# Mixer stage of a two-layer diffusion backbone: a query/key unit projected between the gates, square roots moved behind the fourth attention item, two convolutions on GpSimd

### What is the reference?

```python
def mix_ab(h, w_in, q_g, k_g, rpb, conv_w, conv_b, w_r, b_r, w_i, b_i, lam, w_out, past):
    proj = h @ w_in
    q, k, v, xb, gb = jnp.split(proj, [...], axis=-1)
    q = rms_norm(q.reshape(bsz, t, NA_HEADS, HEAD_DIM), q_g) * (HEAD_DIM ** -0.5)
    k = rms_norm(k.reshape(bsz, t, NA_HEADS, HEAD_DIM), k_g)
    o = context_attention(q, k, v)        # or neighbourhood_attention, with cached keys and a bias
    y_b, hl_f, hl_b = rglru_bidir(xb, gb, conv_w, conv_b, w_r, b_r, w_i, b_i, lam, h0_f, h0_b)
    return jnp.concatenate([o.reshape(bsz, t, NA_WIDTH), y_b], axis=-1) @ w_out

def rglru_coeffs(xc, w_r, b_r, w_i, b_i, lam):      # xc: a 4-tap depthwise convolution of xb
    r = jax.nn.sigmoid(block_diag_linear(xc, w_r, b_r))
    i = jax.nn.sigmoid(block_diag_linear(xc, w_i, b_i))
    log_a = LRU_C * r * jax.nn.log_sigmoid(lam)
    a = jnp.exp(log_a)
    u = jnp.sqrt(-jnp.expm1(2.0 * log_a)) * (i * xc)
    return a, u                                     # then h = a * h + u forwards and backwards, y_b = (h_f + h_b) * gelu(gb)
```

### Which lines change?

Unit 1 of queries and keys is projected between gates 5 to 7, and its second half behind them; unit 5 between gates 10 to 14; unit 6 ahead of the second group of items. The projection of the third block of xb moves from ahead of attention into FILL, and the fill pieces become four or eight matmuls long. ScalarE takes the four square roots behind item 3 and not ahead of attention. The convolutions of the third and fourth block go from VectorE, which read PSUM, to GpSimd, from a copy in SBUF that VectorE makes; there each tap is a multiplication into a scratch tile and an addition. The square of unit 4 goes to VectorE. VectorE's order is changed to match.

```diff
--- before.py
+++ after.py
@@ -86,19 +86,22 @@
 GATE_PP = [0, 2, 0, 1, 0, 1, 0, 1, 2, 0, 1, 0, 1, 0, 1, 0]
 GELU_N = (2, 4, 5, 6)
 
-CONV0, CONV1 = (0, 7, 14, 22), (7, 14, 22, 30)
-
-QK_PP = (3, 0, 3, 3, 3, 3, 3, 3)
-
-FILL = {1: [("ss", 2)], 3: [("q", 3, 0, 6)], 4: [("q", 3, 6, 8), ("k", 3, 0, 4)], 5: [("k", 3, 4, 8)], 8: [("ss", 3)],
-        10: [("xb", 0)], 11: [("xb", 1)],
-        18: [("q", 4, 0, 6)], 19: [("q", 4, 6, 8), ("k", 4, 0, 4)], 20: [("k", 4, 4, 8)], 23: [("ss", 4)],
-        25: [("q", 5, 0, 6)], 26: [("q", 5, 6, 8), ("k", 5, 0, 4)], 27: [("k", 5, 4, 8)],
-        28: [("q", 6, 0, 6)], 29: [("q", 6, 6, 8), ("k", 6, 0, 4)], 30: [("k", 6, 4, 8)], 33: [("ss", 6)],
-        34: [("q", 7, 0, 6)], 35: [("q", 7, 6, 8), ("k", 7, 0, 4)], 36: [("k", 7, 4, 8)], 39: [("ss", 7)],
-        43: [("ada", 3)], 47: [("ada", 4)], 51: [("ada", 5)]}
-
-NORMS_AT = {2: 2, 9: 3, 24: 4, 34: 6, 40: 7}
+CONV0, CONV1 = (0, 7, 14, 25), (7, 14, 25, 36)
+
+V_PS = (4, 5, 4, 5, 0, 1, 0, 1)
+
+QK_PP = (3, 2, 3, 3, 3, 3, 3, 3)
+
+FILL = {1: [("ss", 2)], 2: [("q", 3, 0, 8), ("k", 3, 0, 8)], 6: [("ss", 3)],
+        8: [("xb", 2, 0, 0, 4)], 9: [("xb", 2, 0, 4, 8)], 10: [("xb", 2, 1, 0, 4)], 11: [("xb", 2, 1, 4, 8)],
+        14: [("xb", 3, 0, 0, 4)], 15: [("xb", 3, 0, 4, 8)], 16: [("xb", 3, 1, 0, 4)], 17: [("xb", 3, 1, 4, 8)],
+        20: [("q", 4, 0, 4)], 21: [("q", 4, 4, 8)], 22: [("k", 4, 0, 4)], 23: [("k", 4, 4, 8)], 26: [("ss", 4)],
+        29: [("ss", 6)], 31: [("q", 7, 0, 4)], 32: [("q", 7, 4, 8)], 33: [("k", 7, 0, 4)], 34: [("k", 7, 4, 8)],
+        37: [("ss", 7)], 43: [("ada", 3)], 46: [("ada", 4)], 49: [("ada", 5)]}
+
+ADA_PS = {(0, 11): 4, (0, 14): 5}
+
+NORMS_AT = {3: 2, 7: 3, 30: 6, 38: 7}
 
 
...
@@ -475,14 +478,18 @@
                     elif t == 1:
                         ss(nb, 6 + d)
 
-        def xb(j, t):
+        def xb(j, t, k0=0, k1=8):
             use = ("in", "S0" if j < 2 else "S1")
             filled(use)
             if j == 2:
-                q.wait_ge(s_sig, 8)
+                q.wait_ge(s_qrs, 7)
             if j == 3:
-                q.wait_ge(s_qrs, 7)
-            mm8(PS[(0, 2, 2, 6)[j] + t], slab(use), slice((j % 2) * 128, (j % 2) * 128 + 128), t, s_xbm)
+                q.wait_ge(s_xf, 1)
+            w, c0 = slab(use), (j % 2) * 128
+            for k in range(k0, k1):
+                ins = e.matmul(PS[(0, 2, 6, 6)[j] + t], w[:, k, c0:c0 + 128], H[:, k, tk(t)], start=k == 0, stop=k == 7)
+            if k1 == 8:
+                ins.then_inc(s_xbm, 1)
 
...
@@ -502,10 +509,10 @@
                 q.wait_ge(s_xup, 15 + tt % 2 if tt < 2 else 16)
                 q.wait_ge(s_vf, tt - 1)
                 if tt >= 4:
-                    q.wait_ge(s_sig, 2)
+                    q.wait_ge(s_sig, 7)
             w = slab(("in", "V"))
             for k in range(k0, k1):
-                ins = e.matmul(PS[4 + tt % 2], H[:, k, tt * 128:(tt + 1) * 128], w[:, k, :], start=k == 0, stop=k == 7)
+                ins = e.matmul(PS[V_PS[tt]], H[:, k, tt * 128:(tt + 1) * 128], w[:, k, :], start=k == 0, stop=k == 7)
             if k1 == 8:
                 ins.then_inc(s_vm, 1)
 
@@ -516,15 +523,13 @@
             filled(use)
             if k0 == 0 and half == 0:
                 if u == 1:
-                    q.wait_ge(s_sig, 7)
+                    q.wait_ge(s_sig, 2)
                 elif u == 2:
                     q.wait_ge(s_qrs, 1)
                 elif u == 4:
-                    q.wait_ge(s_cv, CONV1[3])
-                elif u in (3, 5, 7):
+                    q.wait_ge(s_xf, 2)
+                elif u in (3, 5, 6, 7):
                     q.wait_ge(s_qrs, 2 * (u - 1) + 1)
-                elif u == 6:
-                    q.wait_ge(s_adad, ADA_N[ADA_MIX[2]] + 1)
             c0 = half * 256 + (j % 2) * 128
             w = slab(use)
             for k in range(k0, k1):
@@ -573,8 +578,8 @@
             j, c = CALLS[ci]
             q.wait_ge(s_ae, n - 1)
             if n < 2:
+                q.wait_ge(s_vf, 8)
                 q.wait_ge(s_qrs, 3)
-                q.wait_ge(s_cv, CONV1[2])
             if n in (J_END[1], J_END[1] + 1):
                 q.wait_ge(s_sig, 16)
             q.wait_ge(s_qw, 4 * (j + 1))
@@ -600,6 +605,8 @@
             j, c = CALLS[ci]
             if first:
                 q.wait_ge(s_aob, ci - 1)
+            if n == J_END[1]:
+                q.wait_ge(s_adad, ADA_N[ADA_MIX[2]] + 1)
             q.wait_ge(s_ae, n + 1)
             for a, jt in enumerate(tiles):
                 for h in range(2):
@@ -624,7 +631,7 @@
                     elif what[0] == "ss":
                         qk_ss(what[1])
                     elif what[0] == "xb":
-                        xb(3, what[1])
+                        xb(*what[1:])
                     else:
                         if what[1] == 3:
...
@@ -657,21 +664,19 @@
             gates(4)
             qk(0, 1, 4, 8)
             gates(5)
-            values(4, 0, 4)
+            qk(1, 0, 0, 4)
             gates(6)
-            values(4, 4, 8)
+            qk(1, 0, 4, 8)
             gates(7)
+            qk_ss(0)
+            qk(1, 1)
+            values(4)
             values(5)
-            qk_ss(0)
             values(6)
+            qk_ss(1)
             values(7)
-            xb(2, 0)
-            xb(2, 1)
-            qk(1, 0)
-            qk(1, 1)
             qk(2, 0)
             qk(2, 1)
-            qk_ss(1)
             q.wait_ge(s_vz, 8)
             q.wait_ge(s_one, 1)
             q.wait_ge(s_ctx, 48)
@@ -682,12 +687,21 @@
                     gb(j, t)
             gates(8)
             gates(9)
+            gates(10)
+            qk(5, 0, 0, 4)
+            gates(11)
+            qk(5, 0, 4, 8)
+            gates(12)
+            qk(5, 1, 0, 4)
+            gates(13)
+            qk(5, 1, 4, 8)
+            gates(14)
+            ada(*ADA_MIX[1])
+            gates(15)
+            ada(*ADA_MIX[2])
             qk_ss(5)
-            for m in range(10, 16):
-                gates(m)
-            q.wait_ge(s_qrs, 11)
-            ada(*ADA_MIX[1])
-            ada(*ADA_MIX[2])
+            qk(6, 0)
+            qk(6, 1)
             attention(J_END[1], J_END[3])
             q.wait_ge(s_aob, 16)
             q.wait_ge(s_yb, 4)
@@ -916,6 +930,9 @@
                     quotient(ITEMS[n - 2][0])
                 if n in NORMS_AT:
                     qk_rs(NORMS_AT[n])
+                if n == 3:
+                    for jd in range(4):
+                        root(jd)
             quotient(ITEMS[n1 - 1][0])
 
         def tap(j):
@@ -932,13 +949,14 @@
                 gelu(i)
             for m in range(8):
                 sigmoid(m)
-            for jd in range(4):
-                exp_a(jd)
             qk_rs(0)
-            for jd in range(4):
-                root(jd)
+            exp_a(0)
+            exp_a(1)
             qk_rs(1)
+            exp_a(2)
+            exp_a(3)
             attention(0, J_END[1])
+            qk_rs(4)
             for j in (2, 3):
                 gelu2(j)
...
@@ -1163,22 +1181,16 @@
         def vout(tt):
             q.wait_ge(s_vm, tt + 1)
             q.wait_ge(s_dn, 16)
-            e.tensor_copy(out=VF[tt], in_=PS[4 + tt % 2]).then_inc(s_vf, 1)
+            e.tensor_copy(out=VF[tt], in_=PS[V_PS[tt]]).then_inc(s_vf, 1)
 
         def conv(j, step):
 
-            xp, xc = PP[(0, 1, 1, 3)[j]][:], XC[j % 2]
+
+            xp, xc = PP[j][:], XC[j]
             xs, cs = xp.rearrange("p (s t) -> p s t", s=4), xc.rearrange("p (s t) -> p s t", s=4)
             n = CONV1[j] - 8
-            if step == 0:
-                q.wait_ge(s_xbm, (3, 4, 6, 8)[j])
-                q.wait_ge(s_ui, 2 * (j - 1))
-                ts(xc, xp, par("conv_w", 4 + j), par("conv_b", j), ALU.mult, ALU.add).then_inc(s_cv, 1)
             if step == 1:
-                if j < 2:
-                    q.wait_ge(s_c0, j + 1)
-                else:
-                    q.wait_ge(s_cv, n + 1)
+                q.wait_ge(s_c0, j + 1)
                 w = par("conv_w", j)
                 stt(cs[:, :, 1:256], xs[:, :, 0:255], w, cs[:, :, 1:256], ALU.mult, ALU.add).then_inc(s_cv, 1)
                 stt(cs[:, 1:4, 0:1], xs[:, 0:3, 255:256], wm(0, j), cs[:, 1:4, 0:1], ALU.mult, ALU.add).then_inc(s_cv, 1)
@@ -1193,8 +1205,12 @@
                 stt(cs[:, :, 0:254], xs[:, :, 2:256], w, cs[:, :, 0:254], ALU.mult, ALU.add).then_inc(s_cv, 1)
                 stt(cs[:, 0:3, 254:256], xs[:, 1:4, 0:2], wm(3, j), cs[:, 0:3, 254:256], ALU.mult, ALU.add).then_inc(s_cv, 1)
                 q.wait_ge(s_cv, n + 7)
-                q.wait_ge(s_bdm, 4 * (j - 1))
-                e.tensor_copy(out=XCB[j % 2], in_=xc).then_inc(s_cv, 1)
+                e.tensor_copy(out=XCB[j], in_=xc).then_inc(s_cv, 1)
+
+        def xb_f32(j):
+            q.wait_ge(s_xbm, 2 * j + 2)
+            q.wait_ge(s_us, j - 1)
+            e.tensor_copy(out=T2[j - 2], in_=PP[3][:]).then_inc(s_xf, 1)
 
         def i_xc(jd):
...
@@ -1249,6 +1266,11 @@
```

(125 more changed lines are left out.)

### What did one profiled run look like?

The page is one execution under the profiler, slowest core; times in us unless marked ns, Lnnn a source line. Parts: engine busy times, 40 slices in busy tenths (PEclk is TensorE's granted clock), DMA queues, the critical chain, the costliest instruction groups (busy, mean ns, idle before and its releaser), DMA issues.

```text
span 1361.4 us, 17426 instructions; the slowest of 8 cores (1352.9 to 1361.4 us)
## 1 busy us (share of the span) xinstructions
PE 1222.2 (90%) x6414; PEld 564.6 (41%) x6414; DVE 555.5 (41%) x843; ACT 421.5 (31%) x602; POOL 106.1 (8%) x162
## 2 busy tenths in 40 slices
PE   0596999999688578999899999999998999999999
PEld 0242444444243234444344444444444544444444
DVE  0232421236865463545343544445454243432111
ACT  2351111136675865521111233111133245111100
POOL 1200000002301010011000000100000000100000
PEclk9997999999798689999999999999998999999999
DMA  9899755606332439359996304999523513995011
GB/s 175 170 162 169 112 94 92 114 1 105 78 65 45 82 68 165 62 81 168 170 172 106 62 1 73 165 168 170 109 44 125 93 23 55 160 172 102 9 62 55
DMA packets 27938, 139.75 MB, mean 103 GB/s; under 512 B 5072, under 2 KB 5328, under 8 KB 15952
## 3 DMA queue, kind: packets, MB, share of 16 engines
q0 software_dynamic: 22096, 121.12, 53.2%
q1 hardware_dynamic: 5760, 17.52, 3.7%
HBM read 251.33 MB, written 8.40 MB: 191 GB/s over the span
## 4 chain that ended last, share of the span: by engine, by line
PE 79%; DMA 7%; DVE 5%; ACT 4%; issue 3%; POOL 1%; DVEq 0%; ACTq 0%; POOLq 0%; SPq 0%
PE pp L371 43%; PE pp L446 22%; DMA RING<-wgu 4%; PE pp L470 4%; DMA RING<-wada 3%; PE pp L713 2%; ACT SCR L775 2%; PE pp L531 1%; PE pp L606 1%; ACT H L775 1%; PE pp L591 1%; DVE WD L1007 1%; ACT WD L775 1%; PE pp L401 1%; PE pp L594 1%
## 5 line engine op out<-in xcount | busy, mean ns | idle before, releaser
L371 PE MATMUL pp<-H,RING 128*128 128x512 bf16 x2944 | 651.1, 383 | 36.6 <-DMA RING<-wgu 20.6
L371 PEld LDWEIGHTS pp<-H,RING 128*128 128x128 bf16 x2944 | 288.4, 99 | 389.5 <-issue 54.5
L775 ACT ACTIVATE SCR<-pp 128x512 f32<-128x512 f32 (+2 forms) x230 | 154.3, 673 | 547.3 <-PE pp L371 486.4
L446 PE MATMUL pp<-HID,WD 128*128 128x512 bf16 x1408 | 306.3, 379 | 0.0
L1007 DVE TENSOR_TENSOR HID<-SCR,pp 128x512 bf16<-128x512 f32 x176 | 120.9, 687 | 358.3 <-PE pp L371 357.6
L446 PEld LDWEIGHTS pp<-HID,WD 128*128 128x128 bf16 x1408 | 137.1, 98 | 164.3
L1010 DVE SCALAR_TENSOR_TENSOR X<-pp,COEF,X 128x512 f32<-128x512 f32 x96 | 72.1, 751 | 220.7 <-PE pp L446 191.2
L775 ACT ACTIVATE SCR<-X 128x512 bf16<-128x512 f32 (+1 forms) x96 | 58.8, 625 | 221.2 <-DVE X L1010 192.8
L1010 DVE SCALAR_TENSOR_TENSOR SCR<-RING,SCF,SCR 128x512 f32<-128x512 bf16 x133 | 99.6, 749 | 8.7 <-DVE SCR L1014 0.5
L1007 DVE TENSOR_TENSOR SCR<-X,SCR 128x512 f32<-128x512 f32 x96 | 62.2, 685 | 31.3 <-ACT SCR L775 31.2
L775 ACT ACTIVATE H<-SCR,MOD,COEF 128x512 bf16<-128x512 f32 x96 | 71.7, 804 | 7.3 <-DVE SCR L1007 7.2
(11 more groups left out here) (95 smaller groups left out, 617.6 us busy)
## 6 DMA issues: line engine op xcount, KB each, us to landing
RING<-wgu POOLq DMA_DIRECT2D x44, 1024.0 KB, 17.7
RING<-wada POOLq DMA_DIRECT2D x36, 1024.0 KB, 12.1
WD<-wdn POOLq DMA_DIRECT2D x44, 512.0 KB, 24.0
RING<-win POOLq DMA_DIRECT2D x5, 1024.0 KB, 9.0
X<-xin SPq DMA_DIRECT2D x2, 2048.0 KB, 13.3
RING<-wout POOLq DMA_DIRECT2D x4, 1024.0 KB, 10.0
yout<-X SPq DMA_DIRECT2D x16, 256.0 KB, 2.0
RING<-btab POOLq DMA_DIRECT2D x4, 896.0 KB, 9.0
```

Of the source, the lines that this page charges most:

```text
L371: ins = e.matmul(out, wv[:, k, cols], H[:, k, tk(t)], start=k == 0, stop=k == 7)
L446: ins = e.matmul(PS[4 + g % 2], WD[:, f, d * 128:(d + 1) * 128], HID[:, f, tk(t)], start=f == 0, stop=f == NF - 1)
L775: return e.activation(out=out, in_=in_, func=func, **kw)
```

### How fast was the old version?

| | before |
|---|---|
| median of 3 runs | 1358.85 us (1357.23 to 1362.21) |
| the profiled execution, its own time | 1363.25 us |
| its span, slowest core | 1361.4 us (cores: 1352.9 to 1361.4) |
| TensorE matmul busy | 1222.2 us, 90% |
| VectorE busy | 555.5 us, 41% |
| ScalarE busy | 421.5 us, 31% |
| GpSimd busy | 106.1 us, 8% |
| chain that ended last | TensorE 79%, DMA 7%, VectorE 5%, ScalarE 4%, issue 3%, GpSimd 1% |

### What was expected?

The prediction took TensorE to set the pace, starved ahead of the first attention and behind the second gates. Terms -13 + 4 + 2 - 3 + 2 - 1 = -9 us gave 1350 us, range 1341 to 1361.

### Faster or slower?

Run time stayed within half a per cent, down by 0.31%.

| | before | after |
|---|---|---|
| median | 1359.26 us (10 runs) | 1356.42 us (10 runs) |
| ratio to before, 95% interval | | 0.9969 (0.9955 to 0.9982) |
| profiled execution, its own time | 1363.25 us | 1354.17 us |
| its span, slowest core (all cores) | 1361.4 us (1352.9 to 1361.4) | 1352.3 us (1341.0 to 1352.3) |
| GpSimd busy | 106.1 us | 142.2 us |

The kernel became 0.31% faster, 4.2 us by the ratio (0.0031 x 1359). The time of 1356.42 us lies in the range; the forecast gain of 9 us was twice what came, and the outcome is one of "within 0.5%", to which the forecast gave 0.28.

The account below looks back on a forecast made before the run.

Parts of the forecast that it names:

- within 0.5%: Whole kernel: the forecast's middle outcome, chance 0.28, beside faster by over 0.5% (0.57) and slower by over 0.5% (0.15).
- The start of the first attention: Head of the mixer: first scores near 355, 13 us earlier, with the third convolution off that path.
- The roots among the items: First attention: four roots and two table loads cost ScalarE about 7 us, half hidden by sixteen matmuls: plus 4.
- GpSimd against VectorE in the first attention: First attention: two long convolutions on GpSimd slow the quotients, charged plus 2 us.
- the freed VectorE: VectorE relieved of work, together with small fill pieces, credited minus 1 us.
- The second block of gates: Gates 8 to 15: ScalarE's chain stays, so its start hardly moves; plus 2 us, with matmuls between the gates.
- the other possibility: Gates 12 to 15: late GpSimd convolutions cost 15 us or more, about 1366 us; slower by over 0.5% had chance 0.15.
- The second attention: Second group of items: unit 6 leaves the fill, credited minus 3 us.

### Why was the forecast right in direction and wrong in size?

**The main cause.** The change took 12 us off the head of the mixer and 10 us off its second attention, but with two convolutions moved from VectorE to GpSimd the block of gates between the two attentions grew from 23.2 to 39.6 us, and that is where most of the gain went. TensorE stopped there for 7.74 us until GpSimd had finished the fourth block's convolution and for 10.52 us for a weight load issued behind that convolution. With that convolution alone back on VectorE the block took 28.3 us and the kernel 1340.4 us, ratio to the kernel before 0.9863, against 0.9969 for the change. With only the two loads taken ahead of it the block took 34.3 us and the kernel 1348.7 us, ratio 0.9929. With neither convolution on GpSimd the block took 24.7 us. So 15 of the 16 us are GpSimd's convolutions and what they hold back: about 5 are undone by moving the two loads alone, 11 by moving the fourth block's convolution alone, although the third's still delays a load then (9.93 us of waiting).

**The start of the first attention: right.** The forecast had the first scores 13 us earlier, with VectorE's convolution gone from ahead of them and unit 1 projected between the gates; it was 12.2 us. It stayed so (25.6 us from the first gate to the first scores) with both convolutions back on VectorE but behind the start of attention, and that kernel took 1340.6 us, as much as with one of them on GpSimd (1340.4). So this gain comes from the order of the work, and the idle engine gave nothing in total time. One convolution on GpSimd with the loads ahead of it was not run; it may keep the 4.7 us that the third block's convolution gives there.

**The roots among the items: right.** The forecast had them and two table loads hold ScalarE for 7 us, half hidden by sixteen matmuls, plus 4 us. ScalarE was held for 6.9 us, the matmuls took 3.85 of it and TensorE waited 3.17. With the roots put back ahead of attention, and VectorE's copy of unit 2 two squares later, the first attention shortened from 75.2 to 71.0 us; that this is 4 again is partly luck, since there the roots also fill a wait that the forecast did not know of.

**GpSimd against VectorE in the first attention: too dear, and the freed VectorE too cheap.** I charged 2 us for GpSimd operations that block VectorE's and credited 1 for the work taken away. The stage changed by +0.6 us where the terms made +5. With the third block's convolution taken back to VectorE as well (the fourth's was already), the stage grew by 4.7 us, so the relief outweighs the blocking; GpSimd busy beside VectorE was no net loss there. How much the blocking costs by itself was not measured. Part of the gain was eaten by something not in the sum: the attention starts so early that the buffer of unit 0 is still being stored, VectorE waits 6.47 us to copy unit 2 into it, and TensorE 7.27 us behind that.

**The second block of gates: the step that failed.** The sum charged this block plus 2 us and it grew by 16.4. It said 2 because it took ScalarE's chain to set the end of the block, as it had before. The forecast named the other possibility, convolutions that end after the attention and hold up gates 12 to 15 by 15 us or more, and gave it a slower kernel, but left it out of the sum. Laid out in time it would have come out as a near thing and not as nothing. The forecast counted some twenty long operations at 2 to 2.7 us, 40 to 54 us; they start behind the third block's projection, 12 of 28 items into an attention of 75 us, so near 32; they would end 72 to 86 us into it, and gate 12 comes due 8 us behind its end. Measured on the slowest core: sixteen long operations and six short ones took 44.8 us, from 398.46 to 443.27, and began 45.6 us behind the first scores, since the twelve items ahead of them, with the waits for unit 2 and for the roots, took 42 us; gate 8 was reached at 428.23, and gate 12 would have been at 435.8. And nothing in the sum asked what stands behind the convolutions in the same program: an engine that also issues the loads delays the transfers when it computes. Before, GpSimd had idled 3.4 to 23 us ahead of its entries there, and no load stood behind long work.

**Luck.** The time lies in the range because large errors cancelled: the block came out 14.4 us dearer than the sum had it, the two attentions together 11.6 us cheaper (4.4 and 7.2).

The Trainium skill, GPSIMD Engine Reference, section 4.1 (Engine selection), advises VectorE for elementwise work and gives GpSimd about half its speed for two inputs; here an addition of 1023 elements took 2.00 us on GpSimd and a two-input product of 1024 took 1.22 on VectorE (at 449.32), 1.6 times, so the trace agrees roughly. One convolution took 21 to 23 us on GpSimd, against 6.7 on VectorE before (from 359.06 to 365.8), where a tap is one fused operation of 1.28 us and not a product and a sum of 2.83 and 2.00.

**The second attention: right sign, far too small.** Moving unit 6 ahead of the items was credited 3 us. With only unit 6 put back among the items, its norm and VectorE's work with it, the stage took 66.9 us and not 56.0, the whole gain of it, the kernel took 1368.4 us (ratio 1.0071), and the stage did not begin earlier. Ahead of the items the sixteen matmuls stand in time in which TensorE waits for unit 5's scaling (7.58 us without them); among the items they took time and brought a second wait for a scaling (12.5 us for the two, from 466 to 535 us). In the kernel before, the waits from 467 to 534 us show it (total, times, longest), the first being the fourth head pair's scores that wait for the scaling of its units:

```profile
PE pp L591 <- DVE HID L1261: 4.9, 1, 4.9
PE pp L538 <- POOL HID L1465: 2.2, 2, 2.0
```

In the slowest core after, no such wait is over 1 us. These lines could be read before the forecast; I priced only the matmuls.

**From the mixer to the time.** The stages add up to 5.5 us; the ratio says 4.2, and its interval, 2.4 to 6.1 us, holds both. The metric is the slowest core, and the block of gates now ends with a transfer whose length differs by core (12.6 to 13.6 us from the issue of the slab to its use on four cores, 15.6 to 16.5 on the others): the scores of item 28 begin 137.8 to 143.1 us after the first gate, before they began at 135.3 to 137.3. The four cores with the late transfer (141.7 to 143.1) have spans of 1347.5 to 1352.3 us, the others 1341.0 to 1344.1. Why those four are late was not tested.

### What carries over to other kernels?

Before work is moved to an idle engine, lay it out in time: when its input exists, how long it takes there in its new form, when its first reader is due, and which loads or small steps stand behind it in that engine's program. An engine that issues the weight loads is not idle just because its busy share is 8%; put the loads ahead of the long work, or between its parts. And when a piece is moved into a wait, price both ends: what it fills there, and the wait that it takes away where it was.

### What did the runs show of the hardware?

- A GpSimd product with one scalar over a view of four rows of 255 elements took 2.83 us at 429.49, while VectorE was idle (from 427.1 to 433.1); a product and sum with two scalars over 1024 contiguous elements took 1.19 us at 421.82. Whether the shape of the view or the kind of operation makes the difference, the runs don't tell.
- The same 1024-element operation took 3.07 us at 398.46, beside a VectorE scan (398.17, 2.35 us). And a GpSimd product that takes 2.83 us elsewhere took 4.65 at 434.93, beside VectorE products of two SBUF tiles:

```profile
433.10 3.87 DVE L1025 TENSOR_TENSOR WD<-WD 128x1024 f32<-128x1024 f32 x2 [5.99 <-ACT WD L789]
```

  The Trainium skill, SBUF — State Buffer, section "Who interferes with whom", says that a VectorE instruction with two SBUF inputs contends with a GpSimd instruction that reads SBUF, and that the shared port pair is an exclusive lock. These rows agree: the first VectorE product began beside a GpSimd addition (432.76, 2.00 us) and took 2.73 us of these 3.87, where the second, from 435.76, took 1.21; the GpSimd product, begun while the first was running, took 1.8 us more than elsewhere and ended 2.6 us behind the second. In each overlap one side kept its time and the other paid.
- Three loads of 2.9 MB together, asked for within 5 us of each other (424.16 to 429.20, with only the third block's convolution on GpSimd), kept the DMA engines busy from 427 on (share 0.99 to 1.03 in every window of 5 us from 430), and TensorE could use the last of them 20 us after its issue; a fourth load, issued at 441.75, shared the engines at the end. Issued at 395.72, 423.86 and 434.12, with no convolution on GpSimd, the last was there within 11 us, and TensorE did not wait for it.
